# Merging three attention block steps in the last group of each layer of a two-layer encoder step

## The chip, the cores and the metric

The kernel runs on one core of one Trainium2 chip. The metric is the device time of one execution in microseconds. The engines are TensorE (PE in the profile; its weight loads are PEld), VectorE (DVE), ScalarE (ACT), GpSimd (POOL) and SyncE (SP), which issues most of the DMAs. Each runs its own instruction list in order and waits for the others on semaphores.

## The reference, cut to what matters

Two layers work on 1024 prompt frames and 64 sample frames, 1088 columns in all. Each layer has attention, an output projection, and an MLP, each inside RMS norms. Layer 0 has two kinds of attention, layer 1 a third; the last of layer 0's eight groups of heads is forgetting attention, all of layer 1 is band attention.

```python
def forgetting_attention(q, k, v, cum_q, cum_k, q_pos, k_pos):
    s = jnp.einsum('bqhd,bkhd->bhqk', q, k).astype(jnp.float32) * (DK_B ** -0.5)
    decay = jnp.swapaxes(cum_q, 1, 2)[..., :, None] - jnp.swapaxes(cum_k, 1, 2)[..., None, :]
    visible = k_pos[None, :] <= q_pos[:, None]
    p = jax.nn.softmax(jnp.where(visible, s + decay, NEG_INF), axis=-1)
    return jnp.einsum('bhqk,bkhd->bqhd', p.astype(v.dtype), v)
...
    o = jnp.concatenate([oa.reshape(B, T, A_V), ob.reshape(B, T, B_QK)], axis=-1)
    return o @ w_out
```

Every matrix product with a weight is made of three products of a high and a low part of each operand (XH·WH, XL·WH, XH·WL), so each operand has to be split before TensorE can use it.

## The kernel before

Activations lie feature-major: 128 features by columns, in three **chunks** of columns (384, 384, 320). Weights come in **units** of 128 output features. SyncE loads a unit into one of three staging tiles WS0 to WS2 (line 474), ScalarE casts its high part to one of four tiles WH0 to WH3 (line 756), GpSimd subtracts to get the low part in WL0 to WL3 (line 613). Units in WH0 and in WH3 share the staging tile WS0, so the load of a unit into WS0 waits until the low part of the unit that lay there before is done.

A layer's attention runs over eight **groups** of heads. While a group's attention runs, TensorE fills the time with other products: in the first seven groups with the next group's q, k, v projection, in the **last group** of each layer with the output projection of chunk 0: 8 units t = 0 to 7 with 24 products each, 192 in all (line 1533). The first three units go through the heads together (`PRODUCTS["last"]`), so that the eighth head, which is the group's own, is needed only at product 63; products 64 to 71 end units 0 to 2, unit 3 starts at product 72, units 4, 5, 6 and 7 at 96, 120, 144 and 168. A unit from 3 on takes the PSUM bank of the unit three before it, so it waits until ScalarE has emptied that one (line 904).

The attention of the last group goes over nine query **blocks** (0 to 7 of 128 prompt frames, and the sample), in **steps** listed in `SLOTS_LAST`; a block sees more keys the later it is. `SLOT_END["last"]` says at which product each step ends. In step s:

- TensorE writes the scores of the step's blocks (lines 1629 to 1641), then multiplies the values of the blocks of step s-2 (line 1689, called outputs here), then runs products, then, some 55% into the step, transposes the weights of the blocks of step s-1 (line 1668, called the turn). It waits before the scores until the scores of the step before have been read by VectorE and the last transposes have been copied out, and before the turn until VectorE has read this step's scores, since both use the same banks.
- VectorE adds the bias to the scores and takes the row maximum (line 1284, two instructions a block), copies finished outputs (1307) and half of the transposes (1295), and scales the weights (1330).
- ScalarE takes the exponentials (864), copies the other half of the transposes (874), and then does what the step's number asks for: it splits seven heads of a chunk (line 889), splits the group's own head of a chunk (895), empties finished units (904) and casts the weight units that follow (756).
- GpSimd's order is written out by itself: the low parts of heads 3 to 6 of chunk 0 (line 699), the weight unit for t = 3 (613), chunk 1's seven heads, the units for t = 4 and 5, chunk 2's seven heads, then the units for t = 6 and 7 and the first four of what follows.

All of this is one instruction list per engine: what a list has first, the engine does first, and waits for it.

Of the kernel before, what the change touches and what calls it, by code (L numbers as in the profile page):

```python
# [31 lines left out]
SAMPLE = 8  # L32
# [3 lines left out]
         "C": [[7], [6], [5], [4], [3, 2, 0], [1, SAMPLE]]}  # L36
TILE_AT = [0, 4, 7]

SLOTS_LAST = [[2], [1], [0], [5], [4], [3], [7], [6], [SAMPLE]]


SLOT_END = {"A": [28, 56, 82, 106, 132, 156, 174, 194, 216],
            "B": [28, 56, 82, 106, 146, 172, 194, 216],
            "C": [26, 50, 74, 98, 146, 170, 194, 216],
            "last": [0, 14, 30, 46, 63, 85, 107, 129, 150, 171, 192]}
VALUES_AT = 4


# [14 lines left out]
def steps_in(kind, s):  # L63

    p0, _, p1 = slot_products(kind, s)
    return [t for t, m in PRODUCTS[kind][p0:p1] if m == 3 * KT_D - 1]
# [30 lines left out]
class Section:  # L97
# [3 lines left out]
    def __init__(self, kind, layer, reps, per, units=0, att="", g0=0, proj=False, f=0, last=False, nxt=0):  # L101
# [4 lines left out]
        self.base, self.unit, self.loaded = {}, 0, 0  # L106
        self.pace, self.slots = (att, SLOTS[att]) if proj else ("last", SLOTS_LAST)
        self.order = [b for slot in self.slots for b in slot]
# [195 lines left out]
def build_program(nc, x_in, w_in, gains_in, subg_in, bf_in, lam_in, kcache, vcache, logf_cache, alibi, rel_bias,  # L304
# [4 lines left out]
    with ctx:  # L309
# [118 lines left out]
        def ct(buf, c, k, n=1):  # L428

            o, w = CHUNKS[c]  # L430
            return buf[:, 8 * o + k * w:8 * o + (k + n) * w]
# [317 lines left out]
        def _(act):  # L749
# [78 lines left out]
            for sec in SECTIONS:  # L828
# [14 lines left out]
                elif sec.kind == "ATT":  # L843
# [13 lines left out]
                    with runs(act, sec) as i:  # L857
# [33 lines left out]
                        def last_output_hi(c):  # L891
                            t0, w = CHUNKS[c]
                            act.wait_ge(sem["oe"], sec.at(i, "oe", 3 * (c + 1)))
                            act.wait_ge(sem["D"], sec.at(i, "D"))
                            act.copy(ct(XH, c, 7), OT[:, t0:t0 + w]).then_inc(sem["o7h"], 1)
# [18 lines left out]
                        def next_weights(s):  # L914

                            for t in steps_in("last", s):
                                u = t % 4
                                uses = (2 if STAGE[u] == 0 else 1) * (t // 4 + 1) + (u == 3)
                                hi_unit(sec, i, 1 + t, u, uses, sec.at(i, "D", t + 1))
# [6 lines left out]
                        for s in range(len(sec.slots) + 2):  # L926
                            if s == 0 and not sec.proj:
                                for o in range(3):
                                    output_hi(0, o)
                                values()  # L930
                            for k in sec.blocks(s):
                                exps(k, 0)
                                exps(k, 1)
                            if s == 0 and sec.proj:
                                values()
                            if kind == "A":
                                for k in sec.blocks(s - 3):
                                    empty_output(k)
                            if not sec.proj:
                                if s == 8:  # L940

                                    next_weights(7)
                                empty_steps(s, False)
                            for k in sec.blocks(s - 1):
                                empty_turned(k)
                            if sec.proj:
                                if s == len(sec.slots) - 1:

                                    act.wait_ge(sem["S"], sec.at(i, "S", 18))
                                    act.wait_ge(sem["evD"], sec.at(i, "evD", 3))  # L950
                                    act.copy(Qh[:, 0:TOK], QT[:, :]).then_inc(sem["qkhi"], 1)
                                if s in (4, 5):
                                    u = s - 4
                                    hi_unit(sec, i, u, u, 1, sec.at(i, "D", 3 * u + 3))
                                if s == len(sec.slots):
                                    act.wait_ge(sem["evD"], sec.at(i, "evD", 6))
                                    act.wait_ge(sem["kc"], sec.at(i, "kc", 16))
                                    act.copy(Kh[:, :], KT[:, :]).then_inc(sem["qkhi"], 1)
                            else:
                                if s in (4, 7, 10):  # L960
                                    last_output_hi((s - 4) // 3)
                                for c, o0, o1 in {1: [(0, 3, 7)], 4: [(1, 0, 7)], 6: [(2, 0, 7)]}.get(s, []):
                                    for o in range(o0, o1):
                                        output_hi(c, o)
                                if s == 3:
                                    hi_unit(sec, i, 0, 3, 1, 0)
                                empty_steps(s, True)
                                if s != 7:
                                    next_weights(s)
                        if kind == "A":  # L970
                            for k in sec.blocks(len(sec.slots) - 1):
# [9 lines left out]
                elif sec.kind == "OUT":  # L981
                    for t in range(16):
                        q, c, u = t // 8, 1 + t % 8 // 4, t % 4
# [9 lines left out]
                else:  # L993
                    with runs(act, sec) as i:
                        for t in range(12):
                            c, u = t // 4, t % 4
# [17 lines left out]
                        for t in range(12):  # L1014
                            c, u = t // 4, t % 4
# [18 lines left out]
        def _(dve):  # L1034
# [137 lines left out]
            for sec in SECTIONS:  # L1172
# [68 lines left out]
                elif sec.kind == "ATT":  # L1241
# [32 lines left out]
                    with runs(dve, sec) as i:  # L1274
# [100 lines left out]
                        for s in range(len(sec.slots) + 2):  # L1375
                            if s < len(sec.slots):

                                wait(dve, "T", sec.at(i, "T", 1 + sec.until(s - 1) if s >= 2 else 0))
                            for k in sec.blocks(s):
                                scores(k, 0)  # L1380
                                scores(k, 1)
                            if s == 0:
                                dve.wait_ge(sem["T"], sec.at(i, "T", 1))
                                for o in range(-1, 3):
                                    if o == 0:
                                        dve.tensor_copy(V[:, 4:8, :].rearrange("p t q -> p (t q)"), ps[:, 7, :]).then_inc(sem["tD"], 1)
                                    if sec.proj or o == 0:
                                        continue

                                    o = max(o, 0)  # L1390
                                    dve.wait_ge(sem["ohi"], sec.at(i, "ohi", o + 1))
                                    dve.tensor_tensor(ct(XL, 0, o), ct(XL, 0, o).bitcast(f32), ct(XH, 0, o).bitcast(f32), ALU.subtract)\
                                        .then_inc(sem["olo"], 1)
                            for k in sec.blocks(s - 2):
                                empty_output(k)
                            ended = steps_in(sec.pace, s) if sec.proj else []
                            if len(sec.blocks(s)) == 3:
                                empty_dense(ended.pop(0))
                            if kind != "A":
                                for k in sec.blocks(s - 1):  # L1400
                                    empty_turned(k)
                            if sec.g0 == 0 and s == 0:
                                scan(0, N_PROMPT)
                            for k in sec.blocks(s):
                                sums(k)
                            if not sec.proj and s in (4, 8, 10):
                                c = (s - 3) // 3
                                t0, w = CHUNKS[c]
                                dve.wait_ge(sem["o7h"], sec.at(i, "o7h", c + 1))
                                dve.tensor_tensor(ct(XL, c, 7), OT[:, t0:t0 + w], ct(XH, c, 7).bitcast(f32), ALU.subtract)\  # L1410
                                    .then_inc(sem["o7l"], 1)
                            if kind == "A":
                                if s == 8:

                                    low_keys(sec.at(i, "qkhi", 4))
                                for k in sec.blocks(s - 2):
                                    normed(k)
                            if sec.proj and s == len(sec.slots) - 1:
                                low_unit(0)
                                low_queries(sec.at(i, "qkhi", 3))  # L1420
                            if sec.proj and s == len(sec.slots):
                                low_unit(1)
                                if kind != "A":
                                    low_keys(sec.at(i, "qkhi", 4))
                            for t in ended:
                                empty_dense(t)
# [11 lines left out]
                elif sec.kind == "FF":  # L1438
                    with runs(dve, sec) as i:
                        for t in range(12):  # L1440
                            c, u = t // 4, t % 4
# [17 lines left out]
                        for t in range(12):  # L1459
                            c, u = t // 4, t % 4  # L1460
# [434 lines left out]
```

## Time and profile before

| | |
|---|---|
| median of three runs | 2805.69 us (2803.76 to 2805.88) |
| the profiled execution | 2806.59 us |
| its span, first to last instruction | 2804.8 us |
| PE busy | 2762.6 us, 98% of the span |
| PEld, DVE, ACT, POOL busy | 95%, 50%, 31%, 20% |
| mean granted TensorE clock | 0.995 |
| last group, layer 0 | scores from 508.67 us, next section's first product near 580.3 us |
| last group, layer 1 | scores from 1888.42 us, next section's first product near 1955.9 us |

TensorE is busy nearly throughout, so a stretch of the kernel is read by the few places where TensorE waits: who released it, how long it was, and what the granted clock did next. Busy shares of the other engines say little, since each of them works in an order that decides when TensorE gets what it waits for.

### The profile page before, as it was taken

What the parts mean: (1) busy time and instruction counts of PE and PEld (TensorE: products, weight loads), DVE (VectorE), ACT (ScalarE), POOL (GpSimd) and SP (SyncE); (2) the same over time, 40 slices, a digit from 0 to 9 for tenths busy, and PEclk for the clock granted to TensorE, in tenths of its full rate; (3) what the DMA queues carried; (4) which work ended last, traced back from release to release, by engine and by line L of the source; (5) the groups of instructions that cost most, each with busy time, mean ns of one, the idle gap of its engine ahead of it and who ended that gap; (6) DMA issues with size and microseconds to landing.
All of it is one profiled execution on the core that took longest, in us unless ns stands there. A gap on an engine that the chain in (4) does not pass through costs nothing.

```text
span 2804.8 us, 49008 instructions
## 1 busy us (share of the span) xinstructions
PE 2762.6 (98%) x18736; PEld 2675.3 (95%) x18736; DVE 1407.9 (50%) x3182; ACT 866.7 (31%) x1608; POOL 569.0 (20%) x371
## 2 busy tenths in 40 slices
PE   8999999999999999999999999999999999999997
PEld 8999999899999999999989999988999999999997
DVE  6766666657333333333476666665653333333335
ACT  5444433544111111111443344445522111111113
POOL 1111100452121212212320000005412121212124
PEclk9999999999999999999999999999999999999998
DMA  5411221442111111101141111123411111111113
GB/s 182 146 60 60 72 72 72 141 169 80 53 38 52 37 52 37 52 32 58 72 165 63 62 61 71 61 103 122 167 63 38 53 37 52 37 52 37 52 38 128
DMA packets 59158, 210.45 MB, mean 75 GB/s; under 512 B 7016, under 2 KB 16624, under 8 KB 55840
## 3 DMA queue, kind: packets, MB, share of 16 engines
q1 hardware_dynamic: 55648, 174.64, 17.9%
q0 software_dynamic: 3408, 34.42, 3.0%
q8 instruction: 68, 1.11, 0.2%
q14 instruction: 34, 0.28, 0.0%
HBM read 163.36 MB, written 51.97 MB: 77 GB/s over the span
## 4 chain that ended last, share of the span: by engine, by line
PE 95%; DVE 2%; ACT 1%; issue 1%; POOL 1%; DMA 0%; SPq 0%; DVEq 0%; ACTq 0%; POOLq 0%
PE ps L1533 80%; PE ps L1668 4%; PE ps L1689 4%; PE ps L1629 2%; PE ps L1685 1%; PE ps L1639 1%; PE ps L1641 1%; PE ps L1519 1%; PE ps L1511 0%; PE ps L1651 0%; POOL RB L652 0%; ACT XH L776 0%; DMA XRES<-x_in 0%; POOL XL L699 0%; ACT XH L889 0%
## 5 line engine op out<-in xcount | busy, mean ns | idle before, releaser
L1533 PE MATMUL ps<-XH,WH 128*128 128x384 f32 (+1 forms) x3096 | 1024.5, 331 | 19.1 <-DVE WL L1155 7.7
L1533 PE MATMUL ps<-XH,WL 128*128 128x384 f32 (+1 forms) x3096 | 1022.6, 330 | 0.0
L1533 PE MATMUL ps<-XL,WH 128*128 128x384 f32 (+1 forms) x3096 | 1019.8, 329 | 0.0
L1533 PE MATMUL ps<-U,WH 128*128 128x384 f32 (+1 forms) x3072 | 747.8, 327 | 0.0
L613 POOL TENSOR_TENSOR WL<-WS,WH 128x1024 fp32r<-128x1024 f32 x160 | 384.7, 2406 | 1736.2 <-ACT WH L756 1736.2
L1533 PEld LDWEIGHTS ps<-XH,WH 128*128 128x128 f32 x3096 | 583.7, 189 | 28.8 <-issue 25.9
L1533 PEld LDWEIGHTS ps<-XH,WL 128*128 128x128 f32 x3096 | 583.6, 189 | 10.8 <-issue 10.8
L1533 PEld LDWEIGHTS ps<-XL,WH 128*128 128x128 f32 x3096 | 583.8, 189 | 4.4 <-issue 4.4
L1533 PEld LDWEIGHTS ps<-U,WH 128*128 128x128 f32 x3072 | 540.7, 188 | 0.0
L1533 PE MATMUL ps<-U,WL 128*128 128x384 f32 (+1 forms) x1536 | 501.5, 326 | 0.0
L756 ACT CAST WH<-WS 128x1024 fp32r<-128x1024 f32 x208 | 216.9, 1046 | 651.8 <-PE ps L1533 647.3
L1469 DVE TENSOR_TENSOR ACC<-ps,ACC 128x384 f32<-128x384 f32 (+1 forms) x336 | 178.4, 535 | 425.0 <-PE ps L1533 424.9
L1449 DVE SCALAR_TENSOR_TENSOR TU<-ps,RB 128x384 f32<-128x384 f32 (+1 forms) x192 | 102.7, 535 | 397.8 <-PE ps L1533 397.8
L864 ACT ACTIVATE PR<-PR,rows 128x640 f32<-128x640 f32 (+8 forms) x288 | 206.1, 716 | 283.4 <-DVE rows L1284 276.1
L1533 PEld LDWEIGHTS ps<-U,WL 128*128 128x128 f32 x1536 | 288.5, 188 | 0.0
L1002 ACT ACTIVATE U<-TU 128x384 fp32r<-128x384 f32 (+1 forms) x192 | 97.6, 508 | 593.6 <-DVE TU L1449 593.6
L1284 DVE CUSTOM_DVE_ANT_0 PR<-ps,BIAS 128x640 f32<-128x640 f32 (+8 forms) x288 | 196.3, 681 | 61.9 <-issue 58.4
L1295 DVE COPY PT<-ps 128x640 f32<-128x640 f32 (+6 forms) x120 | 72.8, 622 | 158.8 <-PE ps L1668 158.8
L874 ACT COPY PT<-ps 128x640 f32<-128x640 f32 (+8 forms) x160 | 83.5, 544 | 174.2 <-PE ps L1668 173.4
L1668 PE MATMUL ps<-ident,PR 128*128 128x128 f32 (+1 forms) x996 | 126.2, 273 | 1.2 <-DVE rows L1284 0.7
L1668 PEld LDWEIGHTS ps<-ident,PR 128*128 128x128 f32 (+1 forms) x996 | 113.6, 140 | 5.4 <-DVE rows L1284 1.6
L1452 DVE TENSOR_TENSOR TS<-TU 128x384 f32<-128x384 f32 (+1 forms) x192 | 114.1, 594 | 6.6
(136 smaller groups left out, 2103.1 us busy)
## 6 DMA issues: line engine op xcount, KB each, us to landing
WS<-w_in SPq DMA_DIRECT2D x209, 512.0 KB, 4.4
k_out<-KT SPq DMA_DIRECT2D x16, 672.0 KB, 3.2
x_scr<-XRES POOLq DMA_DIRECT2D x6, 1536.0 KB, 5.4
v_out<-VT SPq DMA_DIRECT2D x16, 544.0 KB, 5.0
o_scr<-OT SPq DMA_DIRECT2D x14, 544.0 KB, 2.7
XRES<-x_scr POOLq DMA_DIRECT2D x4, 1536.0 KB, 7.4
BIAS<-nc_scr SPq DMA_DIRECT2D x8, 672.0 KB, 4.8
toep_scr<-rel_scr SPq DMA_DIRECT2D x1, 5120.0 KB, 23.3
```

Of the source, the lines that this page charges most:

```text
L613: pool.tensor_tensor(WL[u][:, :], WS[STAGE[u]][:, :], WH[u][:, :].bitcast(f32), ALU.subtract)\
L756: act.copy(WH[u][:, :], WS[st][:, :]).then_inc(sem["whi"], 1)
L864: act.activation(weights, weights, ACT.Exp, bias=NM[:, q:q + 1], scale=-1.0, accum_out=L[:, q:q + 1])\
L874: ins = act.copy(dst, src)
L1002: act.activation(ct(U, c, u), TU[:, t % 2, 0:w], ACT.Square).then_inc(sem["uhi"], 1)
L1284: dve.tensor_tensor_reduce(out=PR[:, s % 2, m, o:o + n].rearrange("p (b w) -> p b w", b=nb), in0=ps[:, bank:bank + nb, at:at + n // nb], i ...
L1449: dve.scalar_tensor_tensor(out=TU[:, t % 2, 0:w], in0=ps[:, t % 6, 0:w], scalar=0.0, in1=RB[:, o:o + w], op0=ALU.max, op1=ALU.mult).then_i ...
L1452: dve.tensor_tensor(TS[:, t % 2, 0:w], TU[:, t % 2, 0:w], TU[:, t % 2, 0:w], ALU.mult).then_inc(sem["um"], 1)
L1469: dve.tensor_tensor(acc, ps[:, v % 6, 0:w], acc, ALU.add).then_inc(sem["evD"], 1)
L1533: return pe.matmul(bank[:, 0:w], wt, xt, start=m == 0, stop=m == 3 * tiles - 1, skip_group_check=False)
L1668: ins = pe.transpose(both(m)[0:v, (a + n) * P:(a + n + 1) * P], PR[:, s % 2, m, a * P + o:a * P + o + v], ident[:, :])
L1689: ins = pe.matmul(ps[f, 6, c:c + P], V[0:v, t, f], PT[0:v, m, a + o // P, :], **ends)
```

## The change

Three steps of the last group become one: blocks 2, 1 and 0 are scored, transposed and multiplied with their values together. The list of steps gets seven entries in place of nine. Each of the first steps with products gets 24 to 26 of them instead of 14 to 17. The steps in which ScalarE and VectorE do the splits and casts are renumbered: those at 4, 7, 10 move to 2, 5, 8, those at 4 and 6 (seven heads of chunk 1 and of chunk 2) to 3 and 5, the cast of the unit for t = 3 from 3 to 2, and the rule for the casts of step 7 now names step 5. The condition on `empty_dense` keeps a step of three blocks from asking for projection steps where there are none.

```diff
-SLOTS_LAST = [[2], [1], [0], [5], [4], [3], [7], [6], [SAMPLE]]
+SLOTS_LAST = [[2, 1, 0], [5], [4], [3], [7], [6], [SAMPLE]]
...
-            "last": [0, 14, 30, 46, 63, 85, 107, 129, 150, 171, 192]}
+            "last": [0, 24, 50, 76, 102, 126, 148, 170, 192]}
...
                             if not sec.proj:
-                                if s == 8:
-
-                                    next_weights(7)
+                                if s == 6:
+
+                                    next_weights(5)
                                 empty_steps(s, False)
...
-                                if s in (4, 7, 10):
-                                    last_output_hi((s - 4) // 3)
-                                for c, o0, o1 in {1: [(0, 3, 7)], 4: [(1, 0, 7)], 6: [(2, 0, 7)]}.get(s, []):
+                                if s in (2, 5, 8):
+                                    last_output_hi((s - 2) // 3)
+                                for c, o0, o1 in {1: [(0, 3, 7)], 3: [(1, 0, 7)], 5: [(2, 0, 7)]}.get(s, []):
                                     for o in range(o0, o1):
                                         output_hi(c, o)
-                                if s == 3:
+                                if s == 2:
                                     hi_unit(sec, i, 0, 3, 1, 0)
                                 empty_steps(s, True)
-                                if s != 7:
+                                if s != 5:
                                     next_weights(s)
...
-                            if len(sec.blocks(s)) == 3:
+                            if len(sec.blocks(s)) == 3 and len(ended) == 2:
                                 empty_dense(ended.pop(0))
...
-                            if not sec.proj and s in (4, 8, 10):
-                                c = (s - 3) // 3
+                            if not sec.proj and s in (2, 6, 8):
+                                c = (2, 6, 8).index(s)
```

**VectorE at the start of the last group of layer 0.** PR holds the weights, XL_50 the low parts of the heads, V_88 the values. Before, from the second score instruction of block 2 on:

```order
L1284 ISA PR_90,rows_71<-ps,BIAS_89 128x384
L1284 ISA rows_71 128x1
L1392 TENSOR_TENSOR XL_50<-XL_50,XH_49 128x384
L1386 COPY V_88<-ps 128x512
L1392 TENSOR_TENSOR XL_50<-XL_50,XH_49 128x384 x2
L1326 RECIPROCAL rows_71<-rows_71 128x2
L1330 TENSOR_SCALAR PR_90<-PR_90,rows_71 128x384 x2
```

And now, from the last score instruction of block 0 on:

```order
L1284 ISA PR_90,rows_71<-ps,BIAS_89 128x128
L1284 ISA rows_71 128x1
L1392 TENSOR_TENSOR XL_50<-XL_50,XH_49 128x384
L1386 COPY V_88<-ps 128x512
L1392 TENSOR_TENSOR XL_50<-XL_50,XH_49 128x384 x2
L1326 RECIPROCAL rows_71<-rows_71 128x2
L1330 TENSOR_SCALAR PR_90<-PR_90,rows_71 128x384 x2
L1326 RECIPROCAL rows_71<-rows_71 128x2
L1330 TENSOR_SCALAR PR_90<-PR_90,rows_71 128x256 x2
L1326 RECIPROCAL rows_71<-rows_71 128x2
L1330 TENSOR_SCALAR PR_90<-PR_90,rows_71 128x128 x2
```

The four score instructions of blocks 1 and 0 now stand ahead of the splits and the value copy, and the scalings of all three blocks behind them.

**ScalarE where chunk 1's heads are split and units 0 to 2 emptied** (layer 0; PT_91 128x640 is the copy of block 4's turn, OC0_82 receives the finished units). Before:

```order
L895 CAST XH_49<-OT_92 128x384
L889 CAST XH_49<-XL_50 128x384 x7
L864 ACTIVATE PR_90,rows_71<-PR_90,rows_71 128x512 x2
L904 COPY OC0_82<-ps 128x384 x3
L874 COPY PT_91<-ps 128x640
```

And now:

```order
L864 ACTIVATE PR_90,rows_71<-PR_90,rows_71 128x512 x2
L874 COPY PT_91<-ps 128x640
L889 CAST XH_49<-XL_50 128x384 x7
L904 COPY OC0_82<-ps 128x384 x3
L756 CAST WH0_51<-WS0_59 128x1024
```

The seven casts stood ahead of block 4's turn and a step earlier than the emptying; now they stand between that turn's copy and the emptying.

**ScalarE where chunk 2's heads are split** (layer 0; PT_91 128x512, 128x1024 and 128x896 are the copies of the turns of blocks 3, 7 and 6; WH3_54<-WS0_59 casts the unit for t = 7, the WH0_51<-WS0_59 behind it the first unit of what follows). Before:

```order
L874 COPY PT_91<-ps 128x512
L889 CAST XH_49<-XL_50 128x320 x7
L756 CAST WH3_54<-WS0_59 128x1024
L864 ACTIVATE PR_90,rows_71<-PR_90,rows_71 128x896 x2
L874 COPY PT_91<-ps 128x1024
L895 CAST XH_49<-OT_92 128x384
L904 COPY OC0_82<-ps 128x384
L864 ACTIVATE PR_90,rows_71<-PR_90,rows_71 128x320 x2
L756 CAST WH0_51<-WS0_59 128x1024
L874 COPY PT_91<-ps 128x896
```

And now:

```order
L874 COPY PT_91<-ps 128x512
L904 COPY OC0_82<-ps 128x384
L756 CAST WH3_54<-WS0_59 128x1024
L864 ACTIVATE PR_90,rows_71<-PR_90,rows_71 128x896 x2
L874 COPY PT_91<-ps 128x1024
L895 CAST XH_49<-OT_92 128x384
L889 CAST XH_49<-XL_50 128x320 x7
L904 COPY OC0_82<-ps 128x384
L864 ACTIVATE PR_90,rows_71<-PR_90,rows_71 128x320 x2
L756 CAST WH0_51<-WS0_59 128x1024
L874 COPY PT_91<-ps 128x896
```

The seven casts moved from behind the copy of block 3's turn to behind the copy of block 7's turn; the cast of the unit into WH0_51 ahead of the copy of block 6's turn stayed where it was. The lists of GpSimd and SyncE are the same before and now.

## Rows read from the trace of the kernel before

**Rows 1.** The page, the chain of work that ended last, by engine.

```profile
PE 95%; DVE 2%; ACT 1%; issue 1%; POOL 1%; DMA 0%; SPq 0%; DVEq 0%; ACTq 0%; POOLq 0%
```

**Rows 2.** TensorE's waits: engine line <- releaser: us in total, times, longest.

```profile
PE ps L1533 <- DVE XL L1392: 3.2, 2, 1.6
...
PE ps L1629 <- DVE PT L1295: 1.5, 2, 0.7
PE ps L1629 <- DVE rows L1284: 1.0, 2, 0.7
...
PE ps L1533 <- ACT OC L904: 0.9, 2, 0.6
...
PE ps L1689 <- ACT PT L874: 0.7, 1, 0.7
PE ps L1668 <- DVE rows L1284: 0.7, 1, 0.7
PE ps L1668 <- DVE PR L1330: 0.5, 1, 0.5
```

**Rows 3.** Table by stretch, TensorE: stretch, length, PE busy (instructions), clock, DMA, GB/s.

```profile
513.50:517.00 3.50, 3.50 (x12) 0.53 1.00 364
```

**Rows 4.** Timeline, VectorE, scores of blocks 2, 1, 0, layer 0: start, us, instruction.

```profile
509.85 0.56 DVE L1284 CUSTOM_DVE_ANT_0 PR<-ps,BIAS 128x384 f32<-128x384 f32 x1
...
515.00 0.42 DVE L1284 CUSTOM_DVE_ANT_0 PR<-ps,BIAS 128x256 f32<-128x256 f32 x1
...
519.99 0.29 DVE L1284 CUSTOM_DVE_ANT_0 PR<-ps,BIAS 128x128 f32<-128x128 f32 x1
```

**Rows 5.** Timeline, ScalarE, chunk 1's heads and the emptying, layer 0.

```profile
535.47 2.99 ACT L889 CAST XH<-XL 128x384 fp32r<-128x384 f32 x7
...
539.85 1.22 ACT L904 COPY OC<-ps 128x384 f32<-128x384 f32 x3
```

**Rows 6.** Timeline, layer 0, ScalarE, GpSimd, TensorE: chunk 2's heads to block 6's outputs.

```profile
550.71 2.62 ACT L889 CAST XH<-XL 128x320 fp32r<-128x320 f32 x7
...
551.25 6.71 POOL L699 TENSOR_TENSOR XL<-XL,XH 128x320 fp32r<-128x320 f32 x7 [2.49 <-ACT XH L889]
557.93 5.10 POOL L613 TENSOR_TENSOR WL<-WS,WH 128x1024 fp32r<-128x1024 f32 x2
...
566.60 1.05 ACT L756 CAST WH<-WS 128x1024 fp32r<-128x1024 f32 x1 [1.43 <-DMA WS<-w_in]
567.55 0.90 ACT L874 COPY PT<-ps 128x896 f32<-128x896 f32 x1
...
568.50 1.75 PE L1689 MATMUL ps<-PT,V 128*64 128x128 f32 x28
```

**Rows 7.** Timeline, layer 0, three engines: block 7's turn and what follows it.

```profile
556.37 0.33 PE L1533 MATMUL ps<-XH,WH 128*128 128x384 f32 x1
556.54 0.34 PE L1533 MATMUL ps<-XL,WH 128*128 128x384 f32 x1
556.72 1.91 PE L1668 MATMUL ps<-ident,PR 128*128 128x128 f32 x16
...
558.67 1.02 ACT L874 COPY PT<-ps 128x1024 f32<-128x1024 f32 x1 [1.50 <-PE ps L1668]
559.58 0.52 ACT L895 CAST XH<-OT 128x384 fp32r<-128x384 f32 x1
...
560.00 3.52 DVE L1330 TENSOR_SCALAR PR<-PR,rows 128x896 f32<-128x896 f32 x2
```

**Rows 8.** Timeline, layer 1, ScalarE and TensorE: the same places.

```profile
1928.23 2.62 ACT L889 CAST XH<-XL 128x320 fp32r<-128x320 f32 x7
...
1933.68 1.25 PE L1668 MATMUL ps<-ident,PR 128*128 128x128 f32 x10
1934.96 0.69 ACT L874 COPY PT<-ps 128x640 f32<-128x640 f32 x1 [1.53 <-PE ps L1668]
...
1945.20 1.31 PE L1689 MATMUL ps<-PT,V 128*64 128x128 f32 x20 [0.74 <-ACT PT L874]
```

## The prediction, made before the changed kernel ran

> **What bounds the kernel now.** I read first the chain of work that ended last: 95% of it is TensorE [rows 1], and TensorE is busy 98% of the span. So a change of order is worth what it does to TensorE's waits and to its clock, and nothing else. The number of products, scores, turns and outputs stays the same. I read next who TensorE waits for. Seven entries belong to the last groups, two groups in all [rows 2]: 3.2 us for the first split head, 1.5 and 1.0 us at the starts of the second and third scores, 0.9 us for an emptied bank before unit 3, and 0.7, 0.7 and 0.5 us near the end of the group. Together 8.5 us. Then the table by stretch: behind the first wait (1.6 us in each layer) the granted clock was 0.53 for 3.5 us [rows 3], that is, at the lower of its two levels, 1.2 instead of 2.4 GHz, for nearly all of it. That lost 3.5 x 0.47 = 1.6 us of TensorE's work; layer 1 has the same wait, and I take 3.0 us for the two. So all that the change could win in waits and clock is 11.5 us. Last I read the timelines of ScalarE and GpSimd where the change moves casts, since their lists decide when the later units and block 6 can go on.
>
> **The change part by part.**
>
> *The merged start.* It removes 1.6 + 0.3 to 0.7 + 0.7 us of waits a layer, 5.7 in all (the first three entries of rows 2). In their place TensorE may write block 5's scores only when VectorE has read all six scores: 2 x (0.56 + 0.42 + 0.29) = 2.54 us of instructions [rows 4], with the small ones between them about 2.8, from 509.85 to about 512.7. TensorE needs about 3.3 us from 508.67 for the scores of three blocks and the turned values, so it is done near 512.0 and waits 0.7 us; in layer 1 VectorE clears some of the bias first, and smaller scores give a wait of about 1.3. The value copy and the first split, which TensorE waited for before, now run under block 5's scores. After 24 products it comes to the turn of the three blocks, which waits for three scalings and for block 5's scores on VectorE, and after that to block 4's scores, which wait until both engines have copied three turns out. The nearest row is the 0.7 us of the second entry; I take 1.2 us for both waits together, between 0 and 2. Sum after: about 1.9 and 2.5 us, 4.4 in all. Two steps fewer also save the changes between products, turns and outputs. The last product before a turn and the turn start 0.18 us apart, as two products do (0.17) [rows 7], so going in costs nothing that the row shows; I take 0.5 us a layer for all of it, between 0 and 1.
>
> *Chunk 1's heads.* The seven casts take 2.9 us on ScalarE, and the emptying of a unit 0.4 [rows 5]. Before, the casts stood a step ahead. Now they stand between block 4's turn, at product 64, and the emptying of units 0 to 2. Unit 3 starts at product 72 and needs unit 0's bank. From the end of the turn ScalarE needs about 0.7 (copy of the turn) + 2.9 + 0.5 = 4.1 us; TensorE has 8 products of 0.17, 1.5 us. The new wait is 2.6 us in each layer, 5.2 in all, where 0.9 stood before. Nothing hides it: TensorE's list has only unit 3 there.
>
> *Chunk 2's heads.* This is the largest term. Before, a chain ran from these seven casts to block 6's outputs, in layer 0 [rows 6]: casts from 550.71; GpSimd's seven low parts to 557.96; its low parts of the units for t = 6 and 7 to 563.03; only then may the next unit be loaded into WS0, and ScalarE starts its cast at 566.60 after waiting for that DMA; behind this cast in ScalarE's list stands the copy of block 6's turn, at 567.55; block 6's outputs start at 568.50. That is 17.8 us from the first cast. In layer 1 it is 1945.20 - 1928.23 = 17.0, and there TensorE already waits 0.74 us for it [rows 8]. So the chain just fitted. The change starts it behind block 7's turn instead of block 3's. Counting from the start of block 7's turn, the chain now needs: to ScalarE's copy 558.67 - 556.72 = 1.95, the copy 0.9, the cast of the own head 0.5, then 17.8: 21.2 us [rows 6, 7]. TensorE needs 568.50 - 556.72 = 11.8 us for the same stretch, and 0.35 more, since 33 products lie in it instead of 31: 12.1. Block 6's outputs come 9.0 us late in layer 0. In layer 1: 1.28 + 0.6 + 0.5 + 17.0 = 19.4 against 1945.20 - 1933.68 = 11.5, less the two waits of 0.7 that are in it, plus 0.35: 10.4 [rows 2, 8]. Again 9.0 us. The wait shows in two pieces. Unit 6 at product 144 waits for its low part: in layer 0 it is due 3.4 + 0.5 + 6.7 + 2.5 = 13.1 us after the turn's start, and TensorE is there after about 11.3. That is some 1.8 us. Then, four products on, the outputs wait the other 7. Both layers: 18.0 us. Queued behind ScalarE's waiting cast are the copy of block 6's turn and the emptying of unit 4; TensorE waits for the first. GpSimd and SyncE keep their lists, so neither can bring the load forward.
>
> *What goes at the end.* The 0.7, 0.7 and 0.5 us go: the scalings of blocks 6 and S, and the copies that followed, now finish while TensorE waits anyway. They are in the 8.5.
>
> *The port that VectorE and GpSimd share.* Block 7's scaling on VectorE took 3.52 us and ended at 563.52, just after GpSimd's two weight subtractions at 563.03 [rows 6, 7]; one of the two engines held the other. The Trainium skill, "SBUF — State Buffer", section "Who interferes with whom", says that these two engines share one pair of ports, that whoever starts first has it for the whole instruction, and that the other is blocked; the row agrees. By that rule the scaling of block 7, which now runs beside chunk 2's low parts, could hold GpSimd up in its turn, and the chain would grow by about 1 us a layer; this is left out of the sum.
>
> *The clock.* Before: 3.0 us lost. After the 7 us wait of each layer I count a loss as in rows 3, 1.6; behind the 2.6 us wait it may fall too, and I take half, 0.8. That is 4.8 in all, 1.8 more than before, between -3 and +3.4.
>
> **The sum**, against the profiled execution of 2806.6 us: waits 4.4 + 5.2 + 18.0 = 27.6, less 8.5, gives +19.1; the clock +1.8; two steps fewer -1.0. That is +19.9, 2826.5 us. The median of the runs is 0.9 lower than the profiled execution, so 2825.6, rounded to **2826 us**.
>
> **The rivals.**
>
> *The merge runs as it is drawn, and the new waits are not there.* Then the start's 5.7 us go with its clock loss of 3.0, the later waits of 1.9 + 0.9 go, and the two steps save 1.0; what comes back at the start is 4.4 at most. That gives 2806.6 - 12.5 + 4.4 - 0.9 = 2797.6, faster. It decides at one place: chunk 2's splits would have to reach GpSimd about 9 us before the end of the chain counted above. The order of ScalarE's list speaks against it, since the casts stand behind block 7's copy. 2%.
>
> *The chain is shorter than it was.* If the load into WS0 were not held by GpSimd's second subtraction but landed early, ScalarE would not wait in front of block 6's copy; only unit 6 would wait, 1.8 us a layer. Then 18.0 becomes 3.6: 2825.6 - 14.4 = about 2811, at the edge between slower and no change. The row of the cast speaks against it: it shows a wait for that DMA, and it ends 3.6 us after GpSimd's pair [rows 6]. 6%.
>
> *More than I count.* The clock falls behind every new wait and at the merged start too, and the ports cost 1 us a layer: 3.4 - 1.8 + 3.2 + 2 gives about 2832; with the load landing a microsecond later 2834. 9%.
>
> **How the numbers follow.** 83% for the forecast, 2826. Its own bounds: down, no clock loss (-4.8), start waits of 0 where I took 1.2 (-2.4), a chain of 1 us less in each layer (-2), not all at once: 2818. Up: 2831. The range reaches to the third rival and some way to the second: 2816 to 2834. 0.2% is 5.6 us, about what a measurement of this kernel can tell from no change. Faster by more than that: 0.02, the first rival. Within it: 0.04, most of the second. Slower: 0.94.
>
> **What would show it.** In the profile after, TensorE's waits should have two entries of about 7 us for ScalarE's copy of a turn ahead of the outputs, two of about 1.8 us for GpSimd's weight subtraction, two of 2.6 us for the emptying, and the 1.6 us waits for the first split should be gone. ScalarE should show its cast into WH0 waiting for the DMA ahead of that copy, with GpSimd's low parts of chunk 2 starting behind block 7's turn. The clock should be low behind the 7 us waits. If those waits are there and the time is still under 2815, a term of the start or the clock was mis-sized by more than I allow. If the copy of block 6's turn is in time, the chain is wrong, and the prediction with it.

## The result and the profile after

The changed kernel takes 2827.07 us (median of 4 runs, 2826.57 to 2829.65) against 2805.32 us before: a ratio of 1.0083, 95% interval 1.0071 to 1.0094. It is slower by 22 us; forecast were 2826 us. Two executions of the kernel before that took 3403.72 and 6955.5 us are left out of all comparisons here. The profiled execution has a span of 2825.4 us, 20.6 more than before's 2804.8, and TensorE is still busy 98% of it.

TensorE's waits in the changed kernel (engine, line waited at, releaser, us in total, times, longest), to be laid beside [rows 2]:

```profile
PE ps L1689 <- ACT PT L874: 13.7, 2, 6.9
...
PE ps L1533 <- ACT OC L904: 5.3, 2, 2.6
...
PE ps L1533 <- POOL WL L613: 3.0, 2, 1.9
...
PE ps L1629 <- DVE rows L1284: 2.8, 2, 1.6
...
PE ps L1629 <- DVE PT L1295: 1.6, 2, 0.8
...
PE ps L1668 <- DVE rows L1284: 0.3, 2, 0.2
```

The entry for the first split (3.2 us, DVE XL L1392) is gone. The wait for the copy of a turned block, 0.7 us before, is now 13.7 us, that for the emptied bank 5.3 instead of 0.9, and the wait for the low part of unit 6 is new with 3.0. Together they are 26.7 us where 8.5 stood: +18.2.

Where the large wait comes from is read on three engines, layer 0, as in [rows 6, 7]. First TensorE in the changed kernel (start, length, instruction, the wait ahead of it):

```profile
540.57 0.45 PE L1533 MATMUL ps<-XH,WH 128*128 128x384 f32 x1 [2.65 <-ACT OC L904]
...
569.15 0.41 PE L1533 MATMUL ps<-XH,WH 128*128 128x384 f32 x1 [1.14 <-POOL WL L613]
...
576.94 3.26 PE L1689 MATMUL ps<-PT,V 128*64 128x128 f32 x28 [6.86 <-ACT PT L874]
```

ScalarE in the same stretch:

```profile
558.58 1.01 ACT L874 COPY PT<-ps 128x1024 f32<-128x1024 f32 x1 [1.67 <-PE ps L1668]
...
559.90 2.62 ACT L889 CAST XH<-XL 128x320 fp32r<-128x320 f32 x7
...
575.04 1.04 ACT L756 CAST WH<-WS 128x1024 fp32r<-128x1024 f32 x1 [11.05 <-DMA WS<-w_in]
575.99 0.90 ACT L874 COPY PT<-ps 128x896 f32<-128x896 f32 x1
```

And GpSimd:

```profile
560.44 6.23 POOL L699 TENSOR_TENSOR XL<-XL,XH 128x320 fp32r<-128x320 f32 x7 [10.96 <-ACT XH L889]
566.63 4.77 POOL L613 TENSOR_TENSOR WL<-WS,WH 128x1024 fp32r<-128x1024 f32 x2
```

Read from GpSimd's rows upwards: it idles 11 us until the casts behind block 7's turn release it, works through the seven low parts and the two units until 571.40, and only then can WS0 be loaded again. ScalarE sits 11.05 us in front of that load, and the copy of block 6's turn, whose input had been ready since about 567 us, stands behind it in the list. In layer 1 the same chain gives waits of 1.89 and 6.84 us.

The clock, in a table by stretch of the changed kernel (stretch, length, PE busy with instructions, granted clock, DMA share, GB/s), beside [rows 3]:

```profile
512.90:519.00 6.10, 5.88 (x40) 1.00 1.02 381
540.60:544.10 3.50, 3.50 (x18) 0.55 0.00 0
570.00:576.90 6.90, 0.09 (x1) 0.62 0.63 225
576.90:581.70 4.80, 4.76 (x33) 0.50 0.35 114
1929.60:1933.30 3.70, 3.68 (x22) 0.57 0.02 4
1963.50:1967.50 4.00, 3.95 (x25) 0.50 0.31 77
```

The start of the group now keeps the full clock. The lower level (1.2 GHz) stands behind both 2.6 us waits, sets in during both 7 us waits, and stays through the 4.8 and 4.0 us behind them in the table.

### The profile page after: what moved, and what is told of

Its sections match the earlier page's. It is cut to its first block, busy times and chain, and to the rows that moved or that the text cites. A ratio compares the mean times of both kernels' runs of the same rounds, so it can differ in the third digit from the quotient of the medians.

```text
span 2825.4 us, 49000 instructions
## 1 busy us (share of the span) xinstructions
PE 2765.1 (98%) x18736; PEld 2679.2 (95%) x18736; DVE 1402.9 (50%) x3182; ACT 866.7 (31%) x1608; POOL 567.4 (20%) x371
## 4 chain that ended last, share of the span: by engine, by line
PE 94%; DVE 2%; issue 1%; POOL 1%; ACT 1%; DMA 0%; SPq 0%; DVEq 0%; ACTq 0%; POOLq 0%
PE ps L1533 79%; PE ps L1668 4%; PE ps L1689 4%; PE ps L1629 2%; PE ps L1685 1%; PE ps L1639 1%; PE ps L1641 1%; PE ps L1519 1%; PE ps L1511 0%; POOL XL L699 0%; PE ps L1651 0%; POOL WL L613 0%; POOL RB L652 0%; DMA WS<-w_in 0%; ACT XH L776 0%
## 5 line engine op out<-in xcount | busy, mean ns | idle before, releaser
L1689 PE MATMUL ps<-PT,V 128*64 128x128 f32 (+1 forms) x1680 | 112.8, 283 | 13.7 <-ACT PT L874 13.7
L1689 PEld LDWEIGHTS ps<-PT,V 128*64 128x64 f32 (+1 forms) x1680 | 92.6, 139 | 30.5 <-issue 15.5
```

Source lines behind the costliest of these rows:

```text
L1689: ins = pe.matmul(ps[f, 6, c:c + P], V[0:v, t, f], PT[0:v, m, a + o // P, :], **ends)
```

## The experiments

Each time is compared with runs of the kernel before made beside it on the same chip, since its own median moved between 2802.7 and 2805.3 us from one such set of runs to the next. In the diffs, the table's key is the block step at which ScalarE casts; its entries are (chunk, first head, last head + 1).

**Each of the two moves undone alone.** The first run puts chunk 2's casts a step earlier, behind block 3's turn as before, and leaves chunk 1's late; the second does the opposite; the third moves both. Their three diffs follow, each with what was expected and what was measured.

```diff
-{1: [(0, 3, 7)], 3: [(1, 0, 7)], 5: [(2, 0, 7)]}
+{1: [(0, 3, 7)], 3: [(1, 0, 7)], 4: [(2, 0, 7)]}
```

> The changed kernel, but ScalarE splits the seven heads of chunk 2 one step earlier, behind the copy of block 3's turn. If the chain from these casts over GpSimd and the load into WS0 to the copy of block 6's turn makes the two 6.9 us waits and the 3.0 us for unit 6, all 16.7 us go, at most 0.5 us stays in layer 1, and the half clock behind them (4.3 us lost) goes too: 2827.1 - 16.2 - 4.3 = about 2806.5 (2804 to 2809). If instead the merged step makes the group late whatever ScalarE's order, the time stays within 4 us of 2827.

Measured: 2805.66 us, ratio 1.0011 (1.0001 to 1.002), as expected. TensorE's waits in this run, as above:

```profile
PE ps L1533 <- ACT OC L904: 5.3, 2, 2.6
...
PE ps L1689 <- ACT PT L874: 0.8, 1, 0.8
```

The copy of block 6's turn is down from 13.7 to 0.8 us, the entry for unit 6's low part is gone, and the 5.3 us for the emptied bank stay. So chunk 2's late casts carry most of the loss, as the chain said.

```diff
-{1: [(0, 3, 7)], 3: [(1, 0, 7)], 5: [(2, 0, 7)]}
+{1: [(0, 3, 7)], 2: [(1, 0, 7)], 5: [(2, 0, 7)]}
```

> The changed kernel, but ScalarE splits the seven heads of chunk 1 one step earlier, as in the kernel before. By the theory the two 2.6 us waits for the emptied bank go (5.3 us) with the half clock behind them (3.4 us); the chain of chunk 2 hangs on block 7's turn and stays: about 2818 (2816 to 2821). If those waits only hide part of the later ones, the later ones grow and the time stays at 2825 to 2827.

Measured: 2818.28 us, ratio 1.005 (1.0034 to 1.0066), as expected. The waits of this run:

```profile
PE ps L1689 <- ACT PT L874: 13.3, 2, 6.7
```

Here the 5.3 us are gone, and the chain stands with this wait and the 3.0 us for unit 6. The two waits are independent of each other, and each belongs to its own row of the table.

```diff
-{1: [(0, 3, 7)], 3: [(1, 0, 7)], 5: [(2, 0, 7)]}
+{1: [(0, 3, 7)], 2: [(1, 0, 7)], 4: [(2, 0, 7)]}
```

> Both moves of the last two runs: only the merged steps are left of the change. By the theory all of the new waits but those at the start go: 2827.1 - 16.2 - 5.3 - 7.7 of clock = about 2798 (2796 to 2801), faster than the kernel before by 0.25%. If the merge itself gains nothing, the time is that of the kernel before, 2805.

Measured: 2802.66 us, ratio 0.9997 (0.9987 to 1.0006): no difference from the kernel before that can be told, where 0.25%, some 7 us, less was expected. A miss. The waits show one entry that should not have been there:

```profile
PE ps L1689 <- ACT PT L874: 3.6, 2, 3.1
```

The 3.1 us are in layer 1. GpSimd there, the unit for t = 3 and then both chunks:

```profile
1908.17 2.38 POOL L613 TENSOR_TENSOR WL<-WS,WH 128x1024 fp32r<-128x1024 f32 x1 [6.85 <-ACT WH L756]
1910.51 7.19 POOL L699 TENSOR_TENSOR XL<-XL,XH 128x384 fp32r<-128x384 f32 x7
1917.66 5.06 POOL L613 TENSOR_TENSOR WL<-WS,WH 128x1024 fp32r<-128x1024 f32 x2
1922.68 6.13 POOL L699 TENSOR_TENSOR XL<-XL,XH 128x320 fp32r<-128x320 f32 x7
1928.77 5.22 POOL L613 TENSOR_TENSOR WL<-WS,WH 128x1024 fp32r<-128x1024 f32 x2
```

ScalarE in the same stretch:

```profile
1904.15 2.99 ACT L889 CAST XH<-XL 128x384 fp32r<-128x384 f32 x7
1907.05 1.05 ACT L756 CAST WH<-WS 128x1024 fp32r<-128x1024 f32 x1
...
1919.79 2.62 ACT L889 CAST XH<-XL 128x320 fp32r<-128x320 f32 x7
...
1937.51 1.04 ACT L756 CAST WH<-WS 128x1024 fp32r<-128x1024 f32 x1 [4.11 <-DMA WS<-w_in]
1938.46 0.69 ACT L874 COPY PT<-ps 128x640 f32<-128x640 f32 x1
```

The casts are early enough, at 1919.79, but GpSimd takes up chunk 2 only at 1922.68, because it is busy without a gap from 1908.17 to 1933.99. From the cast to TensorE's outputs (1939.20) the chain is 19.4 us, against 17.0 in [rows 8]. With the steps closer together, GpSimd's list sets the end of this chain. I had priced the casts' places and not when GpSimd can follow them. Its run of work starts late, too: GpSimd idles 6.85 us for the cast of the unit for t = 3, and in ScalarE's list that cast stands behind chunk 1's seven casts, while GpSimd's list has the unit ahead of chunk 1. By these rows, the cast put ahead of the seven would free GpSimd up to 2.9 us sooner, close to the 3.1 us that TensorE waits. That is an estimate; no run tried it.

**The copy ahead of the waiting cast.** The changed kernel, with one step of ScalarE's list turned round: the copy of block 6's turn is issued ahead of the cast that waits for WS0.

```diff
-if s == 6:
-    next_weights(5)
 empty_steps(s, False)
 for k in sec.blocks(s - 1):
     empty_turned(k)
+if not sec.proj and s == 6:
+    next_weights(5)
```

> The changed kernel, but in ScalarE's list the copy of block 6's turn stands ahead of the cast that waits for the load into WS0. If that order is what TensorE waits for, the two 6.9 us waits and the 4.3 us of half clock behind them go; unit 6's 3.0 us stays, and the copy of the sample's turn, which now stands behind the same cast, comes some 1.9 us late in each layer: about 2813 (2810 to 2816). If TensorE needs the loaded unit itself, the time stays at 2827.

Measured: 2810.42 us, ratio 1.0025 (1.0013 to 1.0037), inside what was expected. This edit shifts later line numbers by one; the waits of this run:

```profile
PE ps L1532 <- ACT OC L904: 5.3, 2, 2.6
...
PE ps L1532 <- POOL WL L613: 3.0, 2, 1.9
...
PE ps L1688 <- ACT PT L874: 1.7, 2, 1.4
```

ScalarE, layer 0:

```profile
568.00 0.91 ACT L874 COPY PT<-ps 128x896 f32<-128x896 f32 x1 [3.00 <-PE ps L1667]
...
576.07 1.05 ACT L756 CAST WH<-WS 128x1024 fp32r<-128x1024 f32 x1 [7.16 <-DMA WS<-w_in]
```

The load is as late as it was: the cast that waits for it starts 18.4 us behind the start of block 7's turn, here (576.07 - 557.64) as in the changed kernel (575.04 - 556.64). Still 12 of the 13.7 us are gone. So TensorE did not lack the late unit; it lacked a copy that stood in line behind it.

**The move without the merge.** Is the merged first step needed for the stall? The kernel before, nine steps, with chunk 2's casts one step later, behind block 7's turn instead of block 3's (the expectation names block 6 for the old place):

```diff
-{1: [(0, 3, 7)], 4: [(1, 0, 7)], 6: [(2, 0, 7)]}
+{1: [(0, 3, 7)], 4: [(1, 0, 7)], 7: [(2, 0, 7)]}
```

> The kernel before, with its nine block steps, but chunk 2's casts, splits and weight part put one block step later (behind the turn of block 7 and not of block 6), which is where they stand in the changed kernel. Theory (the chain of casts, GpSimd's split, the freed ring and the load, with the merge playing no part in it): chunk 2 starts 8 to 9.5 us later on ScalarE in each layer, so the copy of the turned block that stands behind the last weight cast comes 6 to 9 us late and TensorE waits for it twice, 13 to 17 us in all, with the first weights of chunk 2 some 1 to 2 us late as well; with the low clock behind these waits (some 4 us) the time is 15 to 22 us above the kernel before, a ratio of 1.0053 to 1.0078. Rival (the merged first step, which brings the scores and the turns of three blocks together, is needed for the stall): the wait is under 2 us a layer and the ratio under 1.002.

Measured: 2827.14 us, ratio 1.0077 (1.0061 to 1.0092): at the upper end of what was expected, and nearly the whole loss with none of the merge. The waits:

```profile
PE ps L1689 <- ACT PT L874: 12.0, 2, 6.6
...
PE ps L1533 <- POOL WL L613: 4.4, 2, 2.6
```

The rival, that the merged first step is needed for the stall, falls.

**Both casts early and the copy first.** The edits of the third and the fourth run together.

> The changed kernel with chunk 1's casts at step 2 and chunk 2's at step 4, and the copy of block 6's turn ahead of the weight cast that waits for a load. Theory: the 3.6 us that TensorE still waited for that copy with the two casts moved alone (3.1 of them in layer 1) go, and the fall of the clock behind them (some 1.6 us); of the six waits of the last group 4.8 us stay against 8.5 before, the two block steps fewer save 1 to 2.4 us: 5 to 8 us below the kernel before, a ratio of 0.9971 to 0.9982. Rival (the copy only stood last in line, and the late load stops TensorE at the next place that needs its weights, or the merge's saving is given back at the start of the group): the wait moves to the weights of chunk 2 or to the scores with 2 us or more, and the ratio is 0.999 to 1.001.

Measured: 2795.69 us (7 runs), ratio 0.997 (0.9959 to 0.9982), 8.4 us below the kernel before. It beats both kernels. All that TensorE waits for in the last group of layer 1:

```profile
PE ps L1628 <- DVE rows L1283: 1.6, 1, 1.6
PE ps L1628 <- DVE PT L1294: 0.8, 1, 0.8
PE ps L1667 <- DVE rows L1283: 0.2, 1, 0.2
```

These are the waits of the merged start; all others of the group are gone.

**Is it the merge or the copy?** The kernel before with the copy ahead of the cast alone (there the cast stands at step 8).

> The kernel before, with its nine block steps and its places for the casts, and only the copy of block 6's turn put ahead of the weight cast that waits for a load. It asks whether the 8.4 us that the last version won against the kernel before come from the merge or from this copy alone. Theory (the merge, once the casts stand where they stood, is worth some 5 to 8 us, of which 3 to 4 in waits, some 3 in the low clock and the rest in the two steps fewer): here only the wait of 0.7 us for that copy in layer 1 goes, the falls of the clock stay, and the ratio is 0.999 to 1.0005. Rival (the copy's place alone did it): the ratio is 0.998 or less.

Measured: 2800.49 us (11 runs), ratio 0.9988 (0.9979 to 0.9998), a little under what the theory gave; the interval's lower end touches the rival. By the two ratios the merge with well-placed casts is worth another 0.997 / 0.9988 = 0.9982, about 5 us, as small as the expectation allowed. The two ratios come from different chips, and with their intervals the 5 us are known only to some 4 us. The trace of this run held a surprise: the waits of 1.6 us at the two starts are there, the clock is full behind them (layer 0, as in [rows 3]), and no fall stands in the last groups.

```profile
513.30:517.00 3.70, 3.30 (x20) 1.00 1.00 355
```

That led to the last two runs.

**The same two kernels again.** One further trace of each.

> The kernel before, unaltered, for a second trace of it. The question is whether the three falls of the granted clock (513.5, 1431.7 and 1892.5 us, 3.41 us each) belong to the program or to the one execution. Theory (they belong to the execution: the last run had the same waits of 1.6 us and no fall): the waits of the last groups come out within 0.1 us of the first trace, 8.5 us in all, while at least one of the three falls is missing or stands elsewhere, and the span differs from 2804.8 us by 1.6 us for each. Rival (they belong to the program): the same three falls within 1 us of the same places, and a span within 1 us of 2804.8 us.

> The changed kernel, unaltered, for a second trace of it. Theory: the waits come out as in the first trace, 26.7 us within 0.5 us in the last groups, and the low clock during and behind the two waits of 6.9 us is there again (10.24 us long, 3.9 to 4.7 us of work in it), while the 3.41 us falls behind the two waits of 2.6 us may be missing or shifted; span 2822 to 2825.5 us. Rival (all the falls belong to the program): low clock at 540.7, 571.4, 1929.9 and 1957.2 us again, span within 1 us of 2825.4 us.

Measured: spans of 2802.1 us for the kernel before and 2823.6 us for the changed one. First the kernel before, the wait at the start of layer 0's group in the second trace:

```profile
513.21 0.41 PE L1533 MATMUL ps<-XH,WH 128*128 128x384 f32 x1 [1.61 <-DVE XL L1392]
```

and the table by stretch behind it, in both layers:

```profile
513.20:517.00 3.80, 3.34 (x20) 1.00 1.02 375
1891.50:1895.50 4.00, 3.35 (x20) 1.00 1.01 377
```

The same wait, to 0.1 us, and a clock of 1.00 where [rows 3] have 0.53. Then the changed kernel, second trace:

```profile
540.30:544.10 3.80, 3.80 (x40) 1.00 0.01 4
575.10:580.20 5.10, 5.02 (x34) 0.50 0.33 109
1927.90:1931.90 4.00, 4.00 (x26) 0.57 0.02 4
```

The waits agree with the first trace (26.7 us again). Of the two 2.6 us waits, one is followed by the lower clock and one is not; in the first trace both were, in the run with the copy first alone both, in the run with chunk 2 early one of two. Behind the waits of 5.4 to 6.9 us it was low in all four traces that have them. Both expectations were met; the kernel before has a span 2.7 us shorter with two falls fewer in the stretches that are counted below. A difference between chips is not needed for this: in 22 executions of the kernel before on one chip, beside the first four experiments, the mean granted clock lay between 0.995 and 0.997 and the span between 2798.8 and 2806.3 us.

**The account.** For each trace: the waits of the last groups as listed for the kernel, TensorE's work lost to the lower clock (its busy time in stretches of half a microsecond, times one minus the granted clock, from 480 to 620, 1410 to 1460 and 1880 to 2000 us), and what the span differs beyond these two. All differences are to the first trace of the kernel before (8.5, 4.8, 2804.8).

| trace | steps | waits | clock loss | span | span difference | of it not waits or clock |
|---|---|---|---|---|---|---|
| before, second | 9 | 8.8 | 1.7 | 2802.1 | -2.7 | +0.1 |
| casts late, unmerged | 9 | 23.1 | 9.9 | 2825.3 | +20.5 | +0.8 |
| copy first, unmerged | 9 | 7.4 | 0.0 | 2798.7 | -6.1 | -0.2 |
| changed | 7 | 26.7 | 9.7 | 2825.4 | +20.6 | -2.5 |
| changed, second | 7 | 26.7 | 8.1 | 2823.6 | +18.8 | -2.7 |
| chunk 2 early | 7 | 10.9 | 3.4 | 2803.3 | -1.5 | -2.5 |
| chunk 1 early | 7 | 21.1 | 6.8 | 2816.9 | +12.1 | -2.5 |
| both early | 7 | 8.4 | 3.3 | 2800.7 | -4.1 | -2.5 |
| copy first | 7 | 14.8 | 5.0 | 2810.1 | +5.3 | -1.2 |
| both early, copy first | 7 | 4.8 | 1.7 | 2795.6 | -9.2 | -2.4 |

The last column closes within 1 us for the traces with nine steps, and stands at -2.4 to -2.7 for six of the seven with seven steps. The seventh, with the copy first alone, lost its 1.2 us ahead of the groups: the scores of layer 0's last group begin at 509.82 us there, at 508.53 to 508.82 in the other six. Counted inside the groups (from a group's first score over 900 of TensorE's matmuls, less waits over 0.15 us and clock loss), the nine-step traces take 121.9 to 122.3 us in layer 0 and 126.5 to 126.9 in layer 1. All seven others take 120.5 to 120.9 and 125.6 to 126.0. By the means that is 1.4 and 1.0 us less, and it is what the two steps fewer are worth in each layer.

The rows show where such a price lies. Two products start 0.17 us apart [rows 7], but behind block 7's turn the first two are 0.26 apart (changed kernel):

```profile
558.30 0.42 PE L1533 MATMUL ps<-XL,WH 128*128 128x384 f32 x1
558.56 0.33 PE L1533 MATMUL ps<-XH,WL 128*128 128x384 f32 x1
```

Behind block 3's outputs they are 0.28 apart (554.25 and 554.53). Each step has five changes between scores, outputs, products and turns, so two steps fewer are ten changes fewer a layer; by an estimate from the 1.4 and 1.0 us, each costs 0.10 to 0.14 us.

## Why the prediction was right, point by point

*What bounds the kernel.* Right in the main: waits and clock, with the two steps, account for the difference in every trace to within 1.3 us. The "nothing else" was too strong, as the next point shows.

*The merged start.* Taken at 1.9 and 2.5 us, measured 2.1 and 2.6 (1.15 + 0.18 + 0.81 in layer 0). Inside it the split was off: the wait for the six scores was 1.15 and 1.64 us where I had 0.7 and 1.3, the other two together 1.0 where I had 1.2. The removed first-split wait is gone, as said. The two steps were mis-sized: 1.0 us taken, with 2 as the upper bound, 2.5 measured. The bound came from the 0.18 us with which a turn is entered [rows 7]. That reading took one kind of change, the one that costs nothing; behind a turn or behind outputs the second product comes 0.1 us later than usual.

*Chunk 1's heads.* Taken at 2.6 us a layer, measured 2.65 and 2.62. The step holds as it was worked out: the copy, seven casts and an emptying stand between TensorE's turn and its bank.

*Chunk 2's heads.* The step holds, with 16.7 us measured for 18.0 taken: 1.1 + 6.9 and 1.9 + 6.8, against 1.8 + 7 a layer. Counted from the start of block 7's turn (556.64), outputs were to come at 21.2 us and came at 20.3. The chain itself shrank: GpSimd's set took 6.23 us here and 6.71 in [rows 6], its pair 4.77 instead of 5.10. The runs with chunk 2 early and with the move alone show the cause, and the run with the copy first shows the link in ScalarE's list.

*The shared port.* Left out of the sum, rightly, but it acted on this chain, and the other way. The scaling of 3.52 us in [rows 7] is block 6's (896 keys) and not block 7's as I wrote. One low part takes GpSimd 0.87 us. Before, the first two of chunk 2's set took 1.26 and 1.32 us beside block 7's scaling on VectorE (551.03 to 553.06); the first of them:

```profile
551.25 1.26 POOL L699 TENSOR_TENSOR XL<-XL,XH 128x320 fp32r<-128x320 f32 x1 [2.49 <-ACT XH L889]
```

Now only the second took longer, 1.24 us beside the second instruction of block 6's scaling (560.52 to 561.81); it and the next one:

```profile
561.29 1.24 POOL L699 TENSOR_TENSOR XL<-XL,XH 128x320 fp32r<-128x320 f32 x1
562.49 0.87 POOL L699 TENSOR_TENSOR XL<-XL,XH 128x320 fp32r<-128x320 f32 x1
```

The second unit's low part, 2.75 us before, takes 2.44 now. So the 17.8 us read from the kernel before already held some of this, and the moved casts met less of it: 0.8 us less in the set and the pair, not 1 us more. VectorE was held as well. Its scalings of block 6 and of the sample:

```profile
559.91 1.90 DVE L1330 TENSOR_SCALAR PR<-PR,rows 128x896 f32<-128x896 f32 x2
...
568.19 3.39 DVE L1330 TENSOR_SCALAR PR<-PR,rows 128x320 f32<-128x320 f32 x2
```

The pair of 128x320 took 3.39 us, longer than the larger pair, and ended at 571.58, just behind GpSimd's pair (571.40). The rule of the Trainium skill, "SBUF — State Buffer", "Who interferes with whom", agrees with these rows in that the instruction that started second is the one that took longer; the 1 us that I had worked out from it for GpSimd's side is not there. VectorE's delay cost nothing, since TensorE was waiting for ScalarE.

*The clock.* The failed step. I took a loss "as in rows 3" behind each new wait, 1.6 and a half, +1.8 in all; the first trace shows +4.8 and the second, against the second of the kernel before, +6.3. Both lie outside the bounds that I gave, -3 and +3.4. Three things were wrong. Behind both 2.6 us waits of the first trace the clock fell, 1.7 us each, where I took half; this is the larger part of the miss. Behind the 7 us waits the lower level stayed for 4 to 5 us of work, so each cost 2 to 2.5 us and not 1.6. And I took the fall in [rows 3] as the price of that wait, when the same wait passes without it in another execution: the 3 us that the merge was to win in the clock were no fixed part of the kernel before.

*The sum.* It came out at +19.9 against a span difference of 20.6 because the errors cancel: the waits were taken 0.9 too high, the saving of the two steps 1.5 too small, and the clock 3.0 too cheap. The waits, most of the loss, were worked out; that the total came within 1 us is luck. The rivals did not occur. The first of them, the merge with its gain, came about in the version with both casts early and the copy first: it was priced 9.0 us below the kernel before and measured 8.4 below. It needed both sets of casts one step earlier and the copy out of the line.

## What to carry to other kernels

When steps are merged, the places in an engine's list have to be set again by what each cast's followers need; one step later for a set of casts cost as much here as the whole change (1.0077 against 1.0083). An instruction that waits for a load should not stand ahead of a short copy that TensorE needs: turning two entries round took 12 of 13.7 us of waits away while the load was as late as ever. And after moving work earlier, look at when the engine that follows, here GpSimd with 25.8 us of work in a row, can start and whether it keeps the pace.

## What the runs showed of the hardware that was not expected

The lower clock behind a given short wait is not fixed by the program. A wait of 1.6 us was followed by a granted clock of 0.53 in one execution of the kernel before and of 1.00 in another; with waits of 2.6 us it was 0.55 and 1.00 in two executions of the changed one. Where TensorE waited 5.4 to 6.9 us for the copy, in four traces and both layers, the lower level stood in the last part of the wait and in 4 us or more of the work behind it. What decides in the short cases is open. One fall of 3.4 us at half the clock costs 1.7 us of TensorE's work; two traces of the kernel before differ by two of them in the counted stretches, which is as much as many a change of order is worth.
